# Value cache split on VectorE, gates put off, first loads paced, gathers spread and two more load buffers

## What was changed

The high parts of the value cache are made on VectorE (heads 3 and 4, after the operations of the head) in place of ScalarE. The gates' sigmoids are no longer made head by head: VectorE makes gate 0 in head 0, gate 1 in head 3, gate 2 in head 5, gates 3 and 4 in head 6, and gates 5 to 7 in head 7, from head 5 on after it has copied the transposed probabilities. At the start the first input slice goes ahead of the first weights, the third input panel is issued once the first has landed, and the second half of weights once the first half has. The eight gathers of the cached log-forget values wait for one tile of the `kb` unit each. Halves 12 and 13 are loaded into two more buffers that lie over `dk`, once `dk` is read. The turns `run` and `late` are computed ahead of the first three suffix sums.

```diff
--- before.py
+++ after.py
@@ -99,6 +99,16 @@
 UNIT_OF = {(name, j): u for u, (name, j, _, _) in enumerate(UNITS)}
 
 
+def raw_of(i):
+
+    return 2 + i % 2 if i in (2 * U_X0 + 4, 2 * U_X0 + 5) else i % 2
+
+
+def raw_uses(i):
+
+    return sum(raw_of(j) == raw_of(i) for j in range(i + 1))
+
+
 def place_units():
 
     at, user, loads, out = 0, [None] * SLOTS, [0] * SLOTS, []
@@ -127,6 +137,8 @@
 AFTER_SCORES = [3, 4, 5]
 
 SCORED = [1, 2]
+
+GATES_IN = [[0], [], [], [1], [], [2], [3, 4], [5, 6, 7]]
 GLA_NORM = 5
 
 HELD = [MINE, LAST]
@@ -281,6 +293,8 @@
 
         RAW = top[0]
         raw = [keep(f"raw{i}", [P, KT // 2 * WIDE]) for i in range(2)]
+        raw += [nc.alloc_sbuf_tensor_at(f"raw{2 + i}", [P, SLOT], F32, offset=PROBS + size([P, SLOT]) * i)
+                for i in range(2)]
         put = over(RAW, top[0] - RAW)
         gsq, grs = put("gsq", [P, GH, N]), put("grs", [P, GH, N])
         gsc, st = put("gsc", [P, GH, P]), put("st", [P, 2, GDV])
@@ -379,10 +393,13 @@
 
             def weights_half(i):
 
-                if i >= 2:
-                    sp.wait_ge(sem("w_low"), i - 1)
-                sp.dma_start(raw[i % 2][:, 0:KT // 2 * ALL_UNITS[i // 2][1]], IN[f"w_all{i // 2}"][i % 2])\
-                    .then_inc(sem(f"w_raw{i % 2}"), 16)
+                used = [j for j in range(i) if raw_of(j) == raw_of(i)]
+                if used:
+                    sp.wait_ge(sem("w_low"), used[-1] + 1)
+                elif raw_of(i) >= 2:
+                    sp.wait_ge(sem("kd_ready"), 5)
+                sp.dma_start(raw[raw_of(i)][:, 0:KT // 2 * ALL_UNITS[i // 2][1]], IN[f"w_all{i // 2}"][i % 2])\
+                    .then_inc(sem(f"w_raw{raw_of(i)}"), 16)
 
             def inputs(k):
                 if k >= len(xs):
@@ -390,13 +407,16 @@
                 sp.dma_start(xs[k % len(xs)][:, :], xsrc[:, k, :]).then_inc(sem(f"x_raw{k % len(xs)}"), 16)
 
             first, whole = ALL_UNITS[0][1], KT // 2 * ALL_UNITS[0][1]
-            sp.dma_start(raw[0][:, 0:first], IN["w_all0"][0][:, 0:first]).then_inc(sem("w_first"), 16)
             for c in range(CH):
                 part = slice(CW * c, CW * c + CW)
                 sp.dma_start(xs[0][:, part], xsrc[:, 0, part]).then_inc(sem(f"x_first{c}"), 16)
+                if c == 0:
+                    sp.dma_start(raw[0][:, 0:first], IN["w_all0"][0][:, 0:first]).then_inc(sem("w_first"), 16)
             sp.dma_start(raw[0][:, first:whole], IN["w_all0"][0][:, first:whole]).then_inc(sem("w_raw0"), 16)
-            for k in range(1, 3):
-                inputs(k)
+            inputs(1)
+            sp.wait_ge(sem("x_first2"), 16)
+            inputs(2)
+            sp.wait_ge(sem("w_raw0"), 16)
             weights_half(1)
             for k in range(3, KT - 2):
                 inputs(k)
@@ -441,6 +461,7 @@
                                         in_offset=bass.IndirectOffsetOnAxis(ap=idx[:, p:p + 1], axis=0))\
                     .then_inc(sem(loaded), 16)
             for p in range(NPAGE):
+                pool.wait_ge(sem("turn_full"), TURN_OF["kb", p] + 1)
                 gather(lfp[:, p, :], IN["cache_lf"], p, "lfp_loaded")
 
             n_late = [0]
@@ -649,9 +670,6 @@
                 last.then_inc(sem("suffix_full"), 1)
             pe.wait_ge(sem("lg_min"), 5)
             pe.wait_ge(sem("lg_ready"), 2)
-            for i in range(3):
-                suffix(i)
-
             out = turn(("run", 0))
             for i in range(2):
                 mm(out[:, P * i:P * i + P], lg[:, MINE, P * i:P * i + P], upto, start=True, stop=True)
@@ -663,6 +681,8 @@
                 tr(out[:, 32 * i:32 * i + LROWS], kb[0:LROWS, LAST, dims], ident[0:LROWS, 0:LROWS])
                 last = tr(out[:, 64 + 32 * i:64 + 32 * i + LROWS], lg[0:LROWS, LAST, dims], ident[0:LROWS, 0:LROWS])
             turn_done(last)
+            for i in range(3):
+                suffix(i)
             suffix(3)
             suffix(4)
             pe.wait_ge(sem("k_read"), 2)
@@ -1018,11 +1038,11 @@
 
             def high(i):
 
-                act.wait_ge(sem(f"w_raw{i % 2}"), 16 * (i // 2 + 1))
+                act.wait_ge(sem(f"w_raw{raw_of(i)}"), 16 * raw_uses(i))
                 if i // 2 >= 2:
                     act.wait_ge(*unit_done(i // 2 - 2))
                 out = half_unit(whs[i // 2 % 2], i)
-                do(out, raw[i % 2][:, 0:out.shape[1]], ACT.Copy).then_inc(sem("w_high"), 1)
+                do(out, raw[raw_of(i)][:, 0:out.shape[1]], ACT.Copy).then_inc(sem("w_high"), 1)
 
             def keys(n, j, bank):
                 act.wait_ge(sem("k_full"), n)
@@ -1315,13 +1335,6 @@
                         piece(x)
                 if h + 3 < FH:
                     split_head(h + 3)
-                if h in SPLIT_V:
-
-                    act.wait_ge(sem("ss_ready"), 1)
-                    act.wait_ge(sem("vc_loaded"), 16 * NPAGE)
-                    n = SPLIT_V.index(h)
-                    for p in range(NPAGE // 2 * n, NPAGE // 2 * n + NPAGE // 2):
-                        do(vch[:, p, :], vc[:, p, :], ACT.Copy).then_inc(sem("vc_high"), 1)
                 if h == GLA_NORM:
 
                     act.wait_ge(sem("turn_read"), READ["gss1", 0])
@@ -1391,7 +1404,7 @@
                 if i == 2 * U_VB0 - 1:
 
                     out, part = half_unit(whs[i // 2 % 2], i), X_LAST_LOW
-                ve.tensor_tensor(out[part, :], raw[i % 2][part, 0:out.shape[1]],
+                ve.tensor_tensor(out[part, :], raw[raw_of(i)][part, 0:out.shape[1]],
                                  f(half_unit(whs[i // 2 % 2], i))[part, :], ALU.subtract).then_inc(sem("w_low"), 1)
             ve.memset(idle[:, :], 1.0).then_inc(sem("idle_set"), 1)
             first, whole = ALL_UNITS[0][1], KT // 2 * ALL_UNITS[0][1]
@@ -1623,6 +1636,11 @@
                     .then_inc(sem("ks_low"), 1)
                 ve.tensor_tensor(ql[h % 2][rows, :], qT[rows, h // 2, 0:P], f(qs[h % 2][rows, :]), ALU.subtract)\
                     .then_inc(sem("ql_ready"), 1)
+            def gates(some):
+                for g in some:
+                    dve.wait_ge(sem("turn_read"), READ["gb", g])
+                    step(ve.tensor_scalar(sg[:, g, :, :], sg[:, g, :, :], 1.0, None, ALU.add))
+                    ve.reciprocal(sg[:, g, :, :], sg[:, g, :, :]).then_inc(sem("sg_ready"), 1)
             largest(0)
             scaled(0)
             split_low(1)
@@ -1642,15 +1660,23 @@
                                                  op0=ALU.mult, op1=ALU.mult))
                     ve.tensor_tensor(oG[:, :, :], oG[:, :, :], silr[:, :, :], ALU.mult).then_inc(sem("ob_ready"), 1)
 
-                dve.wait_ge(sem("turn_read"), READ["gb", h])
-                step(ve.tensor_scalar(sg[:, h, :, :], sg[:, h, :, :], 1.0, None, ALU.add))
-                ve.reciprocal(sg[:, h, :, :], sg[:, h, :, :]).then_inc(sem("sg_ready"), 1)
+                if h < SCORED[-1] + 4:
+                    gates(GATES_IN[h])
                 if h > 0:
                     turned(h)
+                if h >= SCORED[-1] + 4:
+                    gates(GATES_IN[h])
                 if h + 2 < FH:
                     largest(h + 2)
                 if h + 3 < FH:
                     split_low(h + 3)
+                if h in SPLIT_V:
+
+                    dve.wait_ge(sem("ss_ready"), 1)
+                    dve.wait_ge(sem("vc_loaded"), 16 * NPAGE)
+                    n = SPLIT_V.index(h)
+                    for p in range(NPAGE // 2 * n, NPAGE // 2 * n + NPAGE // 2):
+                        ve.tensor_copy(vch[:, p, :], vc[:, p, :]).then_inc(sem("vc_high"), 1)
                 if h in SCORED:
 
                     n = SCORED.index(h)
```

## The program it belongs to

```python
def reference(...):
    # hp: meta + prompt rows; hs: one row per sample; D_MODEL = 1024, DEPTH = 1
    qa, ka, va, lf, qb, kb, vb, lg, rb, ga, gb = _project_in(hp, w_in, b_f, w_a2, b_a)
    o_a = _fox_prompt(qa, ka, va, lf)          # 8 heads x 64, forgetting attention
    o_b, s_fin = _gla_prompt(qb, kb, vb, lg)   # 4 heads, dk 64, dv 128
    hp = _merge(hp, o_a, o_b, rb, ga, gb, ...)
    hp = _ffn(hp, w_gate, w_up, w_down, ...)   # D_FF = 2816
    # the same for hs, with _fox_sample over the paged cache and _gla_sample on the state

def _fox_sample(q, k, v, lf, ck, cv, clf, page_table):
    k_all = jnp.concatenate([ck[page_table].reshape(b, -1, h, dh), k], axis=1)
    v_all = jnp.concatenate([cv[page_table].reshape(b, -1, h, dh), v], axis=1)
    ...
    return jnp.einsum('bhqk,bkhd->bqhd', jax.nn.softmax(s, axis=-1), v_all)

def _merge(x, o_a, o_b, rb, ga, gb, gla_norm_g, w_pa, w_pb, w_o, g, b):
    ...
    mixed = jax.nn.sigmoid(ga) * y_a + jax.nn.sigmoid(gb) * y_b
    return _layer_norm(ALPHA * x + mixed @ w_o, g, b)
```

## Where the time went without the edit

| what | value |
|---|---|
| time, median of 3 | 453.48 us (453.4 to 453.64) |
| profiled execution, its own time | 453.66 us |
| span of the slowest core | 451.9 us (cores: 444.8 to 451.9) |
| PE busy | 429.3 us, 95% |
| DVE busy | 169.7 us, 38% |
| ACT busy | 154.9 us, 34% |
| POOL busy | 63.8 us, 14% |
| granted clock, cores | 0.985 to 0.995 |
| bytes moved | 80.02 MB, mean 177 GB/s |

### One profiled run, no edit

How to read it: one execution, slowest core, us unless ns; L and a number is a source line. 1 busy time by engine, 2 the same in 40 slices (tenths; PEclk the granted TensorE clock), 3 DMA queues, 4 the chain that set the end, 5 groups by cost and what they waited for, 6 DMA issues and landing times.

```text
span 451.9 us, 8216 instructions; the slowest of 8 cores (444.8 to 451.9 us)
## 1 busy us (share of the span) xinstructions
PE 429.3 (95%) x3478; PEld 407.7 (90%) x3478; DVE 169.7 (38%) x303; ACT 154.9 (34%) x297; POOL 63.8 (14%) x69
## 2 busy tenths in 40 slices
PE   6999799999999899999999899999999999999991
PEld 3999799997999899988999786999799999999991
DVE  3574002891434540032679884354600000001124
ACT  4454017554233621127656995301400000000112
POOL 0006000033000023432830550000000000000000
PEclk9899899999999999999999999999999999999997
DMA  8995000212036555399998432379488986737701
GB/s 197 273 246 166 1 1 1 75 30 85 0 98 182 153 154 191 101 339 310 335 336 278 122 99 88 95 252 333 185 282 290 307 294 239 255 129 251 263 1 47
DMA packets 23526, 80.02 MB, mean 177 GB/s; under 512 B 3528, under 2 KB 6241, under 8 KB 22466
## 3 DMA queue, kind: packets, MB, share of 16 engines
q1 hardware_dynamic: 21618, 74.40, 51.0%
q0 software_dynamic: 1872, 5.10, 3.7%
HBM read 78.09 MB, written 1.40 MB: 176 GB/s over the span
## 4 chain that ended last, share of the span: by engine, by line
PE 71%; DMA 7%; ACT 7%; DVE 6%; issue 2%; SPq 2%; another core or an unknown queue 2%; POOL 1%; ACTq 0%; DVEq 0%
PE psum L742 38%; DMA raw<-w_all 5%; PE psum L595 5%; PE psum L596 4%; PE psum L597 4%; DMA xs<-xT 3%; PE psum L572 3%; PE psum L948 2%; PE psum L953 2%; PE psum L831 1%; ACT wh L1025 1%; DVE wl L1394 1%; SPq L410 1%; PE psum L778 1%
## 5 line engine op out<-in xcount | busy, mean ns | idle before, releaser
L595 PE MATMUL psum<-wh,xh 128*128 128x256 f32 (+1 forms) x208 | 60.3, 290 | 4.1 <-ACT kb L1040 2.2
L596 PE MATMUL psum<-wl,xh 128*128 128x256 f32 (+1 forms) x208 | 59.8, 287 | 0.0
L597 PE MATMUL psum<-wh,xl 128*128 128x256 f32 (+1 forms) x208 | 59.7, 287 | 0.0
L742 PE MATMUL psum<-x,far 128*128 128x129 f32 x512 | 58.0, 275 | 0.1
L742 PEld LDWEIGHTS psum<-x,far 128*128 128x128 f32 x512 | 57.6, 191 | 0.6 <-issue 0.6
L595 PEld LDWEIGHTS psum<-wh,xh 128*128 128x128 f32 x208 | 39.9, 192 | 4.1 <-ACT kb L1040 2.4
L596 PEld LDWEIGHTS psum<-wl,xh 128*128 128x128 f32 x208 | 39.9, 192 | 0.6 <-issue 0.5
L597 PEld LDWEIGHTS psum<-wh,xl 128*128 128x128 f32 x208 | 39.9, 192 | 0.0
L742 PE MATMUL psum<-xown,far 128*128 128x129 f32 x288 | 35.4, 277 | 1.1 <-ACT mrow L1040 0.6
L742 PEld LDWEIGHTS psum<-xown,far 128*128 128x128 f32 x288 | 33.4, 191 | 2.3 <-ACT mrow L1040 0.9
L742 PE MATMUL psum<-hT,far 128*128 128x129 f32 x308 | 34.9, 274 | 0.0
(11 more groups left out here) (331 smaller groups left out, 759.5 us busy)
## 6 DMA issues: line engine op xcount, KB each, us to landing
far<-w_ffn SPq DMA_DIRECT2D x32, 512.0 KB, 5.6
far<-w_down SPq DMA_DIRECT2D x7, 1408.0 KB, 7.5
raw<-w_all SPq DMA_DIRECT2D x19, 512.0 KB
far<-w_own SPq DMA_DIRECT2D x18, 512.0 KB, 17.4
near<-w_ffn SPq DMA_DIRECT2D x12, 512.0 KB, 6.0
near<-w_own SPq DMA_DIRECT2D x8, 512.0 KB, 16.1
xs<-xT SPq DMA_DIRECT2D x7, 522.0 KB, 6.5
far<-w_merge SPq DMA_DIRECT2D x6, 512.0 KB, 17.0
```

The source lines that it names most:

```text
L595: mm(out, xh[:, k, cols_of(t)], high[:, k, :], start=(k == 0), stop=False)
L596: mm(out, xh[:, k, cols_of(t)], low[:, k, :], start=False, stop=False)
L597: last = mm(out, xl[:, k, cols_of(t)], high[:, k, :], start=False, stop=(k == KT - 1))
L742: ins = mm(out, w[:, k, :], x[:, k, :], start=(k == 0), stop=(k == w.shape[1] - 1))
```

## A guess before measuring

TensorE was taken as the bound, busy 429.3 of 451.9 us, so only its waits could be won: 0.8 + 0.7 + 2.0 + 1.3 = 4.8 us, a little lost again on other cores, giving 449.2 us, range 446.3 to 452.2 us.

## Measured

New time over old: 0.9942, so faster.

The changed kernel takes 451.24 us in the median of 5 runs, against 453.48 us before; the ratio to the kernel before is 0.9942, with a 95% interval of 0.9917 to 0.9967, that is 0.3 to 0.8% faster, 2.6 us by the ratio. One of its runs was disturbed (478.81 us); it and the disturbed runs of the kernel before are left out of every ratio and mean here, and the median of its other four is 450.6 us. The profiled execution took 449.92 us; its slowest core (5) spans 448.1 us.

A forecast was written before the change was run, and what follows sets the result against it.

The forecast's parts named there:

- The buffers: Waits for the last input unit's and first value unit's halves (0.8 and 1.3 us): two more buffers win 2.0 us.
- The turns ahead of the suffix sums: TensorE's 0.9 us wait for GpSimd's suffix sums: about 0.7 us of independent work falls into it, winning 0.7 us.
- The start: TensorE's 2.8 us wait for the second input panel's high part: pacing leaves less traffic beside it, winning 0.8 us.
- The heads: Eight copies leave late ScalarE for VectorE, which gives up gate steps; TensorE's wait behind `ssT` mostly goes, winning 1.3 us.
- What VectorE puts off: Three gates in the last head, 6.6 us, done while TensorE multiplies the merge's value halves.
- The strongest way to slower: VectorE's copies delay TensorE 1.5 us or more in heads 3, 4; start stalls ScalarE 3 us; about 455 us; slower: 0.11.

## Afterwards

### Why the prediction was right about the sign and half right about the size

The forecast was 449.2 us, 4.3 us less than before, in a range of 446.3 to 452.2 us, and faster with a chance of 0.8. Measured were 451.24 us and a ratio of 0.9942, 2.6 us less. The main cause of the gain is the two more load buffers: with them alone taken away the kernel took 452.66 us, a ratio of 0.9989 with an interval of 0.9967 to 1.001, the time of the kernel before. What kept the gain small is VectorE's copies of the value cache: with them alone put back on ScalarE the kernel took 448.75 us.

- **The buffers (2.0 us forecast).** Right. The forecast took TensorE's waits of 0.8 and 1.3 us for the end of a serial chain, each buffer loaded again only after VectorE had left it. Taking the buffers away brought waits of 1.6 and 1.1 us back on core 5 and lengthened the stage from the suffix sums to the first head by 2.4 us.
- **The turns ahead of the suffix sums (0.7 us forecast).** Fits: the wait of 0.9 us is gone, and 1.1 us of that stage's gain isn't the buffers'. This wasn't run alone.
- **The start (0.8 us forecast).** Nothing of it was seen. TensorE's waits for the high parts of the input panels add up to 2.9 us a core before, and to 2.9 us over the 40 cores of the five kernels with the new start. With the loads unpaced the mean span of the cores was 446.9 us and with the gathers at once 446.8 us, against 447.0 us for the changed kernel. The start was 1.5 us shorter in one profiled execution, but it varied by up to 6 us between the cores of one execution.
- **The heads (1.3 us gained, forecast).** This step failed. They became 1.6 us longer. The forecast said that ScalarE was the late engine and that VectorE could take the copies for about 5 us because it gave up gate steps of 2.2 us in heads 1, 2 and 4. Three things were wrong in it. The steps given up in heads 1 and 2 lie ahead of the place where VectorE became late. VectorE's row went without a gap from 250.4 to 262.8 us, through head 4 and into head 5, and its copies ran beside GpSimd's subtractions: 3.61 us for four of them, against 1.43 us once GpSimd was held back. And the maximum for the sample and the inverted sums of head 6 stood behind them, so that TensorE waited 1.1 and 1.6 us in a row. The inverted sums came 62.2 us after head 0's maximum, against 60.4 us before, and ScalarE's row behind them was late in turn: it read `mB`, the bank with the sample's maximum that TensorE waits for, at 68.65 us against 67.1 us. With GpSimd held back these were 60.6 and 67.0 us, the heads took 91.0 us in place of 92.9, and the kernel 448.53 us, ratio 0.9901.
- **The clock (nothing forecast).** After the two waits in a row TensorE's granted clock was 0.66 for 5 us (a mean over time at its two levels, 1.2 and 2.4 GHz). That cost next to nothing. TensorE worked slower in a time in which it would have waited for `mB` anyway: on a core where the clock stayed at 1.00 behind the same two waits it waited 1.46 us for `mB`, and the heads took 92.6 us, as on the cores where the clock fell. Only on three cores of the changed kernel, where the lower clock lasted longer, did the heads take 0.7 to 0.8 us more, 0.3 us in the mean.
- **Why the heads could not be made shorter than before.** The wait of 1.3 us behind the transposed scores of the sample (`ssT`) did go with the copies, as forecast, but was not to be won. With GpSimd held back TensorE had done the scores computed in head 5 2.5 us sooner than before (61.1 against 63.6 us after head 0's maximum) and had lost all of it when it got past `mB`: ScalarE read that at 67.0 us, against 67.1 us before and 67.1 us with the copies on ScalarE. With `mB` read ahead of ScalarE's table loads the heads became 0.4 us shorter on six cores and the kernel took 448.5 us, ratio 0.9904.
- **What VectorE puts off (hidden, by the forecast).** Right: the three gates in the last head were done at 286.6 us on core 5, and VectorE then still waited 1.05 us for TensorE's first merged panel.
- **The end (nothing forecast).** From VectorE's last operation to the end of the span it took 4.9 us before and 7.05 us after, in the mean of the cores of one execution each. Over all executions it doesn't show: the mean span fell by 1.8 us, and the buffers, the turns and the heads give 1.95 us of that, with nothing left for the start and the end together.
- **The strongest way to slower**, copies on VectorE pushing TensorE back by 1.5 us or more in heads 3 and 4 each, with a stall at the start on top, was the right mechanism for one of the two heads; the paced loads brought no stall of 3 us.

So the number fell into the range with some luck: of the four terms one had the wrong sign and one came to nothing, and the other two gave 3.55 us in place of 2.7.

Two pages of the Trainium skill bear on this. "SBUF — State Buffer", in its section "Who interferes with whom", says that VectorE and GpSimd share a pair of ports as an exclusive lock, taken by VectorE's copies in their two-port mode, and by its instructions with two inputs in SBUF against a GpSimd instruction that reads there. The trace agrees: a copy took 1509 ns in place of 411 beside GpSimd's subtractions, and the maximum of two rows of 8 numbers took 0.93 us, and the like operation right behind it 0.15. "TensorE: Matmul & The Clock Gate", Part 1, says that the clock is gated and that activity releases it. The traces agree as far as this: the clock fell behind the two waits in a row on 27 of 32 cores, and on none of the 32 cores whose waits there were shorter or further apart.

### What to carry to other kernels

When work moves from a late engine to another, list the receiving engine's row at that very place, in time order, with what stands behind the new work and with what GpSimd does at that moment; relief some heads earlier is no room. When TensorE's clock falls behind a wait, don't add up what it lost by the clock: look for the next thing that TensorE takes from another engine, and compare when it gets there with a core whose clock stayed up. Here five us at 0.66 looked like a loss of 1.7 us and cost nothing on five cores; on three, where the lower clock lasted longer, 0.7 to 0.8 us. Stages at the very start and end of one profiled execution can differ by 2 us by chance; the mean span of the cores over all executions shows whether such a difference stays. A wait that ends a serial chain of load, convert and free is worth another buffer, and that gain came through nearly whole.

### What the runs showed of the hardware that wasn't expected

The last stores, four of 129 KB on each core, took longer the closer two neighbouring cores finished, each by its own time. Median time to landing on core 3 of the kernel before, whose neighbour core 2 was 4.6 us ahead of it, and on core 5 of the changed kernel, whose neighbour core 4 was 0.2 us off:

```profile
out_y<-x SPq DMA_DIRECT2D x4, 129.0 KB, 3.1
```

```profile
out_y<-x SPq DMA_DIRECT2D x4, 129.0 KB, 5.6
```

Over all eight profiled kernels there are 32 pairs of cores (0 and 1, 2 and 3, and so on). Each core's times count from its own first instruction. From VectorE's last operation to the end of the span:

| distance of the pair's last operations | pairs | us from last operation to end |
|---|---|---|
| 0.2 to 1.0 us | 10 | 6.6 to 8.8 |
| 1.2 to 2.3 us | 11 | 5.4 to 7.1 |
| 2.5 to 5.6 us | 11 | 4.2 to 5.8 |

In the profiled execution of the kernel before the cores' last operations were spread over 6.6 us, in that of the changed one over 2.3 us, which goes with the 2.15 us more at its end. The change doesn't make the cores even, though: the spans of its cores lay 3.5 to 6.7 us apart in its four executions, and 3.2 to 9.7 us in 27 of the kernel before. This is a relation over the profiles; no run varied the distance alone. The Trainium skill's page "HBM Reference", in its section "Specifications (TRN2)", says that the two cores of a domain share its bandwidth. Whether that is the cause no run here shows: core 5 of the changed kernel moved 48 GB/s in its last slice, against over 300 in others.

The same copy of 128x512 from fp32 to fp32r, SBUF to SBUF, took 619 ns on ScalarE in the mean and 411 to 427 ns on VectorE while GpSimd was kept off it.

The same two waits of TensorE, 1.1 and 1.6 us with 0.4 us of work between, were followed by a lower granted clock on 27 of 32 cores and not on the other 5.
